# Low part of the keys held in both 64-row halves, one buffer for each key head

**Profile.** One profiled execution on the slowest core, in us unless ns is written; L12 is line 12 of the kernel. 1 busy time (PEld: TensorE's weight loads), 2 busy tenths in 40 slices (PEclk: granted clock), 3 DMA queues, 4 the chain that ended last, 5 costly groups with the idle time before them and its releaser, 6 DMA issues.

```text
span 359.1 us, 4195 instructions; the slowest of 8 cores (356.9 to 359.1 us)
## 1 busy us (share of the span) xinstructions
PE 345.2 (96%) x1596; PEld 275.2 (77%) x1596; DVE 217.9 (61%) x347; ACT 153.6 (43%) x272; POOL 65.2 (18%) x58
## 2 busy tenths in 40 slices
PE   5999999999999999999999999999999999999992
PEld 3877787878787787778878888888888888888881
DVE  1698699666677987879765453544445354422166
ACT  3693526434565766667461331313323313212142
POOL 1070980000202606426350000000000000000031
PEclk9899999999999999999999999999999999999997
DMA  7973313321001120121338444132231313240015
GB/s 180 270 209 106 117 61 118 117 68 58 7 2 58 58 68 1 60 66 59 119 66 254 157 142 142 61 118 75 103 117 58 117 60 117 82 137 17 0 44 191
DMA packets 12213, 34.67 MB, mean 97 GB/s; under 512 B 2336, under 2 KB 2848, under 8 KB 12192
## 3 DMA queue, kind: packets, MB, share of 16 engines
q1 hardware_dynamic: 12048, 34.39, 30.2%
q10 hardware_dynamic: 144, 0.00, 0.0%
HBM read 32.29 MB, written 2.10 MB: 96 GB/s over the span
## 4 chain that ended last, share of the span: by engine, by line
PE 78%; DVE 11%; DMA 3%; ACT 3%; issue 3%; SPq 1%; POOL 1%; POOLq 0%; DVEq 0%
PE bank L1033 23%; PE bank L1034 22%; PE bank L1035 22%; PE bank L1142 3%; PE bank L1129 3%; DMA arena_f<-in_x_t 3%; DVE w_lo L706 2%; DVE h_lo L712 2%; PE bank L1127 2%; PE bank L1154 2%; PE bank L1155 2%; DVE arena_r L810 1%; DVE u L741 1%; ACT h_hi L495 1%; POOL x_rstd L373 1%
## 5 line engine op out<-in xcount | busy, mean ns | idle before, releaser
L1033 PE MATMUL bank<-h_hi,w_hi 128*128 128x512 f32 (+1 forms) x288 | 109.5, 380 | 1.2 <-DVE w_lo L706 1.2
L1034 PE MATMUL bank<-h_lo,w_hi 128*128 128x512 f32 (+1 forms) x288 | 106.8, 371 | 0.0
L1035 PE MATMUL bank<-h_hi,w_lo 128*128 128x512 f32 (+1 forms) x288 | 106.7, 370 | 0.0
L706 DVE TENSOR_TENSOR w_lo<-raw,w_hi 128x1024 fp32r<-128x1024 f32 (+1 forms) x52 | 63.4, 1226 | 52.6 <-ACT w_hi L490 52.6
L1033 PEld LDWEIGHTS bank<-h_hi,w_hi 128*128 128x128 f32 x288 | 54.2, 188 | 14.2 <-issue 3.1
L1035 PEld LDWEIGHTS bank<-h_hi,w_lo 128*128 128x128 f32 x288 | 54.2, 188 | 9.8
L1034 PEld LDWEIGHTS bank<-h_lo,w_hi 128*128 128x128 f32 x288 | 54.3, 189 | 9.3
L490 ACT ACTIVATE w_hi<-raw 128x1024 fp32r<-128x1024 f32 (+1 forms) x52 | 50.9, 989 | 20.1 <-PE bank L1035 20.1
L472 POOL TENSOR_TENSOR y_rstd<-y_ms,minus_half 128x1 f32<-128x1 f32 x4 | 2.7, 663 | 162.3 <-DVE y_ms L942 162.2
L578 ACT ACTIVATE arena_f<-arena_f 128x512 f32<-128x512 f32 x16 | 10.1, 632 | 45.5 <-DVE arena_f L804 45.5
L804 DVE TENSOR_TENSOR arena_f<-bank,rstd_row 128x512 f32<-128x512 f32 x26 | 17.8, 685 | 18.5 <-PE bank L1035 18.5
(11 more groups left out here) (142 smaller groups left out, 525.5 us busy)
## 6 DMA issues: line engine op xcount, KB each, us to landing
raw<-in_w_in SPq DMA_DIRECT2D x32, 512.0 KB, 3.4
raw<-in_w_ab SPq DMA_DIRECT2D x8, 512.0 KB, 3.6
raw<-in_w_out SPq DMA_DIRECT2D x8, 512.0 KB, 3.3
arena_f<-in_x_t SPq DMA_DIRECT2D x8, 384.0 KB, 11.2
arena_f<-in_x SPq DMA_DIRECT2D x4, 512.0 KB, 4.9
out<-arena_f SPq DMA_DIRECT2D x8, 256.0 KB, 2.2
raw<-in_w_in SPq DMA_DIRECT2D x4, 256.0 KB, 6.8
g_final<-in_final_g SPq DMA_DIRECT2D x1, 512.0 KB, 16.5
```

Of the source, the lines that this page charges most:

```text
L706: nc.vector.tensor_tensor(w_lo[:, w % SPLITS, 0:n], raw[:, w % RAWS, 0:n], w_hi[:, w % SPLITS, 0:n].bitcast(F32), ALU.subtract).then_inc(s ...
L1033: nc.tensor.matmul(dst, a[0], b[0], start=start, stop=False)
L1034: nc.tensor.matmul(dst, a[0], b[1], start=False, stop=False)
L1035: return nc.tensor.matmul(dst, a[1], b[0], start=False, stop=stop)
```

**Starting point.**

| | us |
|---|---|
| median of 3 runs | 361.3 (360.95 to 361.58) |
| profiled execution, span of the slowest core (core 4) | 359.1 |
| spans of the 8 cores in it | 356.9 to 359.1 |
| TensorE matmul busy | 345.2 (96%) |
| VectorE busy | 217.9 (61%) |
| ScalarE busy | 153.6 (43%) |
| GpSimd busy | 65.2 (18%) |

**Task.**

```python
h = rms_norm(x, norm_g[l])
proj = jnp.einsum('bsd,de->bse', h, w_in[l])
q, k, v, z_a, u_b, z_b, g_a, g_b = jnp.split(proj, offsets, axis=-1)
attn = windowed_gqa(q, k, v, attn_sink[l]) * jax.nn.silu(z_a)
y_a = jnp.einsum('bsc,cd->bsd', attn, w_branch_a[l])
pool = multiscale_pool(u_b, pool_w[l], pool_scale[l]) * jax.nn.silu(z_b)
y_b = jnp.einsum('bsc,cd->bsd', pool, w_branch_b[l])
merged = jax.nn.sigmoid(g_a) * y_a + jax.nn.sigmoid(g_b) * y_b
x = x + jnp.einsum('bsd,de->bse', merged, w_out[l])
return rms_norm(x, final_norm_g)
```

**Patch.**

`k_lo` becomes two buffers of 128 x 768 outside the arena, one for each key head, and `v` moves down in the arena. VectorE's two subtractions write the half that belongs to the head, as before. A new ScalarE step, `key_lo_both`, waits for them and copies each half into the other half of its buffer (two instructions of 64 x 768); it stands behind the weight split of q1 and ahead of `query_hi(1)`. The second score pass uses all 128 rows of `qa[kv]` and of `k_lo[kv]`, so it also adds query low times key low. TensorE's first wait is for the new semaphore. The reserved scratch for dynamic DMAs is set to 1024.

```diff
-        k_lo = arena_r[:, 8 * T + 2 * HT:8 * T + 3 * HT]
-        v = arena_r[:, 8 * T + 3 * HT:8 * T + 5 * HT]\
+        k_lo = [sb(f"k_lo{i}", [P, HT], F32R) for i in range(2)]
+        v = arena_r[:, 8 * T + 2 * HT:8 * T + 4 * HT]\
             .rearrange("p (b v s f) -> p b v s f", b=NT, v=2, s=2)
...
+            def key_lo_both():
+
+                act.wait_ge(k_lo_done, 1)
+                for kv in range(2):
+                    rows, to = slice(kv * HD, (kv + 1) * HD), slice((1 - kv) * HD, (2 - kv) * HD)
+                    ins = nc.scalar.activation(k_lo[kv][to, :], k_lo[kv][rows, :].bitcast(F32), ACT.Copy)
+                ins.then_inc(k_lo_both, 1)
...
                 if j == 0:
                     key_hi()
+                if j == 1:
+                    key_lo_both()
                 query_hi(j)
...
-                    ins = nc.vector.tensor_tensor(k_lo[rows, :], k_t[rows, :],
+                    ins = nc.vector.tensor_tensor(k_lo[kv][rows, :], k_t[rows, :],
                                                   k_hi[kv][rows, :].bitcast(F32), ALU.subtract)
...
-                    pe.wait_ge(k_lo_done, 1)
+                    pe.wait_ge(k_lo_both, 1)
...
-                    nc.tensor.matmul(dst, qa[kv][rows, j, queries], k_lo[rows, keys], start=False,
+                    nc.tensor.matmul(dst, qa[kv][:, j, queries], k_lo[kv][:, keys], start=False,
                                      stop=True).then_inc(qk_done, 1)
...
-    nc = bacc.Bacc("TRN2", target_bir_lowering=False, num_devices=1)
+    nc = bacc.Bacc("TRN2", target_bir_lowering=False, num_devices=1, dynamic_dma_scratch_size=1024)
```

More of the change, by code:

```diff
@@ L210, in build @@
         k_lo_done = sem("k_lo_done")
+        k_lo_both = sem("k_lo_both")
         v_turned = sem("v_turned")
@@ L1113, in scores @@
                 b, kv = divmod(n, 2)
-                rows = slice(kv * HD, (kv + 1) * HD)
                 keys = slice(b * P, (b + 3) * P)
```

**Effect.** Change in run time: -3.0%.

| | before | changed |
|---|---|---|
| median, us | 361.12 (360.88 to 361.58, 4 runs) | 350.33 (349.74 to 350.60, 4 runs) |
| profiled span of the slowest core, us | 359.1 (core 4) | 348.0 (core 1) |
| spans of the 8 cores, us | 356.9 to 359.1 | 346.5 to 348.0 |

The ratio of the times is 0.9703, with a 95% interval of 0.9691 to 0.9715: 10.8 us faster, where the prediction said 10.4 and 350.9 us. The changed kernel's lines stand 10 or 11 higher: L1127 is now L1137, L1129 L1139, L1033 to L1035 L1044 to L1046, L1142 L1152, L1154 and L1155 L1164 and L1165, L854 L865, L875 L886, L888 L899, L804 L815, L810 L821. ScalarE's new copies are L554.

A forecast was written before the change was run, and what follows sets the result against it. TensorE, 78% of the chain that ended last, was taken as the bound. Saving 11.8 us on it, less 0.46 and 0.87 for VectorE, gave 10.4: 361.3 to 350.9 us; the forecast's own range was 349.2 to 352.5, chance 0.70.

The forecast's parts named there:

- The spacing P of a full-row pass: TensorE's distance between starts of 384-column full-row score passes: estimated at 0.177 and 0.168 us, taken as 0.173.
- The bound of 0.26 from above: Upper limit for a full-row score pass's spacing: 0.26 us, L1127's spacing in front of the 64-row pass before the change.
- the rival built on it: Full-row 384-column passes keep a spacing of 0.26 us: 5.7 us saved, 355.6 us; chance 0.07.
- The stretches with scores: TensorE's attention steps: tighter score passes save 1.56 us in step 0, 1.46 in each other step, 11.8 in all.
- Head 3 ahead of the transposes: TensorE, each step but step 0: this stretch goes from 0.63 to 0.35 us, saving taken as 0.29.
- A single head: TensorE, one head's scores ahead of a dense slice: 0.86 us becomes 0.47, saving 0.39.
- What VectorE gives back: Head 2 waits for VectorE's maximum of head 0: 0.46 us lost in step 4, 0.87 in step 6.
- The mechanism: On TensorE, 64-row score passes stop weight loads overlapping matmuls: 32 waits, 7.3 us in total, would go with full rows.
- What the change added: Two ScalarE copies, 1.7 us, hidden in its idle ahead of L560: cost 0, with 1.2 us to spare.
- the bound in every step: Rival: VectorE limits five more attention steps, losing 3.9 us more: 6.5 saved, 354.8 us; chance 0.12.
- nothing changes: Rival: L1129's late load has another cause than its 64 rows, so the time stays 361.3 us; chance 0.04.
- The clock: Rival: TensorE's granted clock falls, 1.4 us per fall; one in every attention step gives 362.1 us; chance 0.03.

The follow-up runs named there:

- narrow window sums: The changed kernel with GpSimd's later window additions (all but the first of each group) cut to 16 columns: 347.5 us, ratio 0.964 to the kernel before.
- both regroupings: Two variants of the kernel before: a pair's high passes ahead of its low passes, 358.49 us; both score passes on 64 rows, 358.02 us.
- the two kernels with the later read-out: The changed kernel, steps 2, 4, 6: VectorE's zb read-out behind the maxima of heads 0 and 1, 350.65 us; with the output sum too, 350.87 us.
- The early copies: The changed kernel with ScalarE's two copies ahead of the high part of q0, not behind the weight split of q1: 353.9 us, ratio 0.9803.

**Why the prediction held, step by step.**

**The spacing P of a full-row pass** was taken as 0.173, from a line between two shapes and from durations; 0.175 was measured. The bound of 0.26 from above, and the rival built on it, fell with that.

**The stretches with scores.** The pair of an even step takes 0.82 us, as predicted. That of an odd step takes 0.93, predicted 0.92:

```profile
104.92 0.33 PE L1137 MATMUL bank<-arena_r,qa 128*128 128x384 f32 x1
...
105.85 0.39 PE L1045 MATMUL bank<-h_lo,w_hi 128*128 128x512 f32 x1
```

Head 3 ahead of the transposes takes 0.34 to 0.36 (118.69 to 119.05 is 0.36), predicted 0.35. A single head takes 0.47 in step 2, as predicted. The sum of 11.8 us stands.

**A term was missing.** Each stretch was measured to the second dense matmul because the first dense spacing is stretched too, but behind head 3 come the transposes and the count stopped at the first of them. From the first transpose to the dense matmul behind them the kernel before has 1.29 us in step 4 (126.23 to 127.52), and the changed one 1.22 (119.05 to 120.27), in other steps 1.23. First the row of the kernel before, then that of the changed one:

```profile
127.52 0.37 PE L1033 MATMUL bank<-h_hi,w_hi 128*128 128x264 f32 x1
```

```profile
120.27 0.37 PE L1044 MATMUL bank<-h_hi,w_hi 128*128 128x264 f32 x1
```

Seven times 0.06 is 0.4 us, and with it the total on TensorE is 12.2. The prediction put this part of the way back to 128 rows at nothing.

**What VectorE gives back.** In step 4 a wait of 0.46 was predicted and 0.39 measured. Head 2 starts 9.65 us after L1139 of head 3, predicted 9.80; the 0.15 between them is VectorE's weight low part in this run of work, 1.97 us in place of 2.12. In step 6 an interval of 10.60 was predicted and 10.54 measured (129.12 to 139.66). The step lost 0.87: with the transposes counted TensorE alone would have come 1.04 earlier, and it came 0.17 earlier. In step 2 a margin of 0.31 was predicted and 0.32 measured, and there is no wait at head 2 in steps 2, 3, 5 and 7. One small loss is not in the sum, the 0.1 us by which the first load after the new wait of step 4 lies open. The account is 12.2 - 0.4 - 0.9 - 0.1 = 10.8 us, against 10.81 in the trace. It comes out step by step as well. From one step's first score to the next one's (in step 7 to the last value pass) the changed kernel saves 1.58, 1.46, 1.53, 1.52, 1.04, 1.51, 0.66 and 1.51 us; with the missing term the account gives 1.56 in step 0, 1.03 in step 4, 0.65 in step 6 and 1.52 in the others. The narrow window sums bear out the mechanism: with the neighbour gone, both waits go.

**The forecast of 350.9 us** was 0.6 above the 350.33 measured. The missing term makes 0.4 of that. The other 0.2 is the start of the sum, 361.3 us from three runs, where four runs have a median of 361.12.

**The mechanism.** The prediction held that the late load comes with the 64 rows. Putting back the rows alone returns all of the time. The rule of "TensorEngine Tiling (Array Packing)" in the Trainium skill, that a change of the tiling mode drains the engine, agrees with both regroupings. It says more than the prediction drew from it: what is paid for is the change, some 0.4 us there and back, and not the pass. The rule of "TensorE: Matmul & The Clock Gate", Part 3, also in the Trainium skill, that a load overlaps only across row groups, does not hold here: loads of 0.19 us run under full-row score passes 0.17 us apart.

**What the change added.** The copies cost 0, as predicted, with 1.24 us to spare (1.2 predicted). The prediction also said that without their cover the 1.7 us would delay what is behind them; one place earlier in ScalarE's order they cost 3.6. That price is the copies' own length. It leaves out the wait for VectorE that ScalarE then serves in front of the high part of q0, and the lower clock after an idle of 3 us. No run takes away the cover alone, with the copies in their place. This did not decide the forecast, since the cover held.

**The rivals.** VectorE did not become the bound in every step, but it was close: the two kernels with the later read-out get waits in steps 5 and 7 from moving 0.7 us of work. That nothing changes is excluded by the run that puts back the 64 rows alone. The clock did not make it slower: it is 1.00 from 75 to 162 us, with an idle of 1.13 us in step 6. The early copies show that such a loss exists, at an idle of 3 us.

Two things stay open: why an excursion costs 0.4 us (the runs show where it is paid, not by what), and 0.5 us of the gain with narrow window sums.

**What to carry to other kernels.**

Count the changes of row count in TensorE's order, not the passes with few rows: each excursion costs about 0.4 us here, so fill the rows with a copy where another engine has idle time for it, or put passes with the same rows next to each other. When TensorE gets faster, find in each step the engine that releases it and compute its margin; work without a close reader can go behind the release, work that another engine waits for can't. A copy that is hidden costs nothing, and the same copy a place earlier in ScalarE's order cost 3.6 us, twice its length, for it brought its wait with it, and a lower clock behind that.

**What was not expected of the hardware.**

- 64-row passes of 384 columns follow each other at 0.17 to 0.18 us, as full-row passes do; only the first and the last of a run of them pay, 0.41 us together.
- The granted clock fell on four of the eight cores after an idle of 2.96 to 3.04 us, to spacings of 0.43 us for 512 columns, and on core 3 came back some 4 us after the idle; four others with 2.49 to 2.97 us kept it. An idle of 1.13 us changed nothing.
- Two normalisations of 128 x 384 on VectorE take 0.75 us with GpSimd's window sums narrowed, and 2.19 us with two full ones of 2.17 us beside them.
